# The last turn of the second mixer: where copies, subtractions, pair sums and one scaling stand, and which PSUM banks three products use

### What does this kernel compute?

```python
conv_in, z, xbc, dt_raw, g_conv, g_ssm = split(h @ w_in)
u = a_half * sigmoid(b_half)
u = causal_depthwise_conv(u, conv_dw_w, conv_dw_b)        # 31 taps
u = silu(layer_norm(u, conv_ln_w, conv_ln_b))
y_conv = u @ w_conv_out
xbc = silu(causal_depthwise_conv(xbc, ssm_conv_w, ssm_conv_b))   # 4 taps
y = ssd_chunked_scan(...) + d_skip * xs                   # 4 groups of 8 heads
y = y * silu(z)
yg = yg * rsqrt(mean(yg * yg, axis=-1) + eps)             # per group
y_ssm = (yg * ssm_norm_w) @ w_ssm_out
merged = sigmoid(g_conv) * y_conv + sigmoid(g_ssm) * y_ssm
return merged @ w_out
```

### What does the change do?

Five edits, all in the last turn:

1. Unit 58 leaves `TURN_UNITS`; POOL subtracts it. DVE's subtraction of unit 57 and `group_out(1)` move ahead of the short convolution of group 3.
2. ACT copies the upper halves of units 58 and 59 (and so waits for gates 0 and 1) ahead of the first SiLU pass, that of unit 60 ahead of the third pass. `mean_out(2)` moves between the first and second pass. The sigmoids of gates 0 and 1 move ahead of the eight squares.
3. POOL does all four pair sums behind the subtraction of unit 61, directly ahead of the other three variance adds. Before, two stood behind unit 59 and two behind unit 60.
4. PE does `ln_var` after `gate_conv(5)`, `new_state(3, 1)` and `turn_x(3, 2)`; before, it stood ahead of them.
5. `turn_x(3, 0)` takes the bank of `group_sum(2)`, and gate 7 takes the bank of `turn_x(3, 2)`. The rotation shifts with it.

```diff
-        TURN_UNITS += [MIX_FIRST + G_UNITS * NG + j for j in (1, 2)]
+        TURN_UNITS += [MIX_FIRST + G_UNITS * NG + 1]
...
-            turn_x(g, 0)
+            turn_x(g, 0, at[("group_sum", g - 1)])
             gate_conv(4)
             new_state(g, 0)
             turn_x(g, 1)
+            gate_conv(5)
+            new_state(g, 1)
+            turn_x(g, 2)
             out = take(("ln_var",), ("ln_log", 1))
             pe.wait_ge(*at_count("ln_added", KD - 1))
             mm(out[:, :], ones, ln_square[:, 0, :]).then_inc(S("ln_var_done"), 1)
-            gate_conv(5)
-            new_state(g, 1)
-            turn_x(g, 2)
             gate_conv(6)
             new_state(g, 2)
             turn_x(g, 3)
             all_acs(g, 0)
-            gate_conv(7)
+            gate_conv(7, at[("x_tok", g, 2)])
...
             squares(g - 1, 0, 1, 2, 3)
+            after("g_conv", 0)
+            after("g_conv", 1)
             xbc_silu(g, 0, 1)
-            after("g_conv", 0)
+            mean_out(g - 1)
             xbc_silu(g, 2, 3)
-            after("g_conv", 1)
+            after("g_conv", 2)
             xbc_silu(g, 4, 5)
-            mean_out(g - 1)
+            act.wait_ge(*at_count("group_added", 3 * (NG - 2) + 2))
+            for n in range(2):
+                gate_conv(n)
+            upper_through(at[("unit", "g_conv", 3)])
             for k in range(KD):
                 act.wait_ge(*at_count("ln_centred", k + 1))
                 act.activation(ln_square[:, k, :], conv_y[:, k, :], ACT.Square).then_inc(S("ln_square"), 1)
-            upper_through(at[("unit", "g_conv", 3)])
-            for n in range(4):
+            for n in range(2, 4):
                 gate_conv(n)
...
-                if G_UNITS * NG + 3 <= at_u <= G_UNITS * NG + 4:
-                    for i in range(2):
-                        add_ln_pair(2 * (at_u - G_UNITS * NG - 3) + i)
+                if at_u == G_UNITS * NG + 5:
+                    for i in range(KD // 2):
+                        add_ln_pair(i)
...
+                if g == NG - 2:
+                    turn_lower(TURN_UNITS[-1])
+                    group_out(g - 1)
                 for two in range(3):
                     ssm_conv(g + 1, two)
-                if g:
+                if 0 < g < NG - 2:
                     group_out(g - 1)
```

More of the change, by code:

```diff
@@ L2123, in b_and_c, with turn_x @@
                 last.then_inc(S("cb_done"), 1)
-            def turn_x(g, tt):
-                out = take(("x_tok", g, tt), ("x_tok", 7 * g + min(2 * tt + 2, 7)))
+            def turn_x(g, tt, b=None):
+                out = take(("x_tok", g, tt), ("x_tok", 7 * g + min(2 * tt + 2, 7)), b)
                 pe.wait_ge(*at_count("xbc", 6 * g + 6))
@@ L2238, in pe_mix2, with gate_conv @@
             conv_tiles = [(conv_hi_r[:, k, :], conv_y_r[:, k, :]) for k in range(KD)]
-            def gate_conv(n):
-                project(("g_conv", n), ("sig", n + 1), h_tiles, None, None)
+            def gate_conv(n, b=None):
+                project(("g_conv", n), ("sig", n + 1), h_tiles, None, None, b)
             def conv_out(n):
@@ L2623, in ssm_conv @@
                 for tap in range(3):
-                    if two == 0 and tap == 1:
+                    if two == 0 and tap == 1 and g < NG - 1:
                         turn_lower(TURN_UNITS[2 * g])
@@ L2632, in ssm_conv @@
                         dve.scalar_tensor_tensor(x, src, w, x, ALU.mult, ALU.add).then_inc(S("xbc_conv"), 1)
-                if two == 1:
+                if two == 1 and g < NG - 1:
                     turn_lower(TURN_UNITS[2 * g + 1])
```

### What does the profiler show before the change?

The page is one execution under the profiler, slowest core; times in us unless marked ns, Lnnn a source line. Parts: engine busy times, 40 slices in busy tenths (PEclk is TensorE's granted clock), DMA queues, the critical chain, the costliest instruction groups (busy, mean ns, idle before and its releaser), DMA issues. The chain is left out here.

```text
span 1759.8 us, 26709 instructions
## 1 busy us (share of the span) xinstructions
PE 1664.0 (95%) x10744; PEld 1257.8 (71%) x10744; DVE 959.7 (55%) x1380; ACT 612.7 (35%) x1074; POOL 771.7 (44%) x389
## 2 busy tenths in 40 slices
PE   6999999998997888999999999899999999999998
PEld 4878678877333335778787877678887688888887
DVE  6796988654111014768888989665567422222112
ACT  4342732633322215433555544755222311111000
POOL 0442166341110112233342434534455488888884
PEclk9999999999998999999999999999999999999999
DMA  8926234456999995222122222223656233333332
GB/s 308 340 106 168 84 111 147 170 206 236 390 421 425 424 422 236 84 90 84 60 85 71 85 72 72 60 69 123 245 220 234 73 99 100 100 97 96 97 106 72
DMA packets 69127, 294.38 MB, mean 167 GB/s; under 512 B 9475, under 2 KB 9475, under 8 KB 56592
## 3 DMA queue, kind: packets, MB, share of 16 engines
q1 hardware_dynamic: 63104, 277.94, 44.0%
q0 software_dynamic: 4320, 7.93, 1.2%
q10 hardware_dynamic: 1584, 6.82, 1.0%
HBM read 286.56 MB, written 18.09 MB: 173 GB/s over the span
## 5 line engine op out<-in xcount | busy, mean ns | idle before, releaser
L3819 POOL TENSOR_TENSOR lo_ring<-ring,hi_ring 128x1024 fp32r<-128x1024 f32 x80 | 208.7, 2611 | 283.2 <-ACT hi_ring L3029 281.0
L3088 PE MATMUL bank<-h_lo,hi_ring 128*128 128x512 f32 x648 | 253.9, 392 | 0.0
L3088 PE MATMUL bank<-arena 64*64 64x64 f32 (+7 forms) x1736 | 196.3, 362 | 33.9 <-DMA arena<-weights_dram 26.8
L3088 PE MATMUL bank<-mix_h_hi,lo_ring 128*128 128x512 f32 x576 | 225.9, 392 | 0.0
L3088 PEld LDWEIGHTS bank<-arena 128*64 128x64 f32 (+2 forms) x1736 | 99.1, 146 | 117.7 <-issue 108.7
L3088 PE MATMUL bank<-mix_h_hi,hi_ring 128*128 128x512 f32 x416 | 165.8, 398 | 6.6 <-DVE lo_ring L2640 3.5
L2620 DVE SCALAR_TENSOR_TENSOR arena<-bank,col,arena 128x511 f32<-128x511 f32 (+14 forms) x240 | 156.5, 725 | 0.0
L3029 ACT ACTIVATE hi_ring<-ring 128x1024 fp32r<-128x1024 f32 x86 | 91.3, 1063 | 145.0 <-PE bank L3088 145.0
L3088 PEld LDWEIGHTS bank<-h_lo,hi_ring 128*128 128x128 f32 x648 | 122.4, 189 | 25.8
L3088 PE MATMUL bank<-ffn_h_hi,lo_ring 128*128 128x512 f32 x352 | 137.1, 390 | 0.0
L3088 PEld LDWEIGHTS bank<-mix_h_hi,lo_ring 128*128 128x128 f32 x576 | 109.1, 189 | 22.2 <-issue 0.5
(11 more groups left out here) (492 smaller groups left out, 3931.2 us busy)
## 6 DMA issues: line engine op xcount, KB each, us to landing
ring<-weights_dram SPq DMA_DIRECT2D x200, 512.0 KB, 3.5
arena<-weights_dram SPq DMA_DIRECT2D x61, 1024.0 KB, 23.4
arena<-mod_weights_dram SPq DMA_DIRECT2D x54, 512.0 KB, 5.2
late<-mod_weights_dram SPq DMA_DIRECT2D x42, 512.0 KB, 4.3
ring<-weights_dram SPq DMA_DIRECT2D x15, 1024.0 KB, 25.6
hT<-weights_dram SPq DMA_DIRECT2D x10, 1024.0 KB, 27.1
late<-weights_dram SPq DMA_DIRECT2D x5, 1024.0 KB, 28.5
xT<-x_dram SPq DMA_DIRECT2D x4, 1024.0 KB, 6.0
```

The lines of the kernel that those rows point to most:

```text
L3088: return pe.matmul(out, lhsT, rhs, start=start, stop=stop, skip_group_check=True)
L3819: pool.tensor_tensor(ring_r[:, u % RING, :], ring[:, u % RING, :], hi_unit(u).bitcast(F32), ALU.subtract).then_inc(S("split"), 1)
```

### What were the times without the change?

| | us |
|---|---|
| median of three runs | 1767.19 (1764.75 to 1767.32) |
| the profiled execution, whole | 1761.58 |
| its span, first to last instruction | 1759.8 |
| PE busy in the span | 1664.0 (95%) |
| the last turn, up to the start of gate 7 | about 1080 to 1141 of the span |

### What did the forecast say?

A chain beside PE, ending in the sigmoid of gate 5, was taken to bound the kernel: gate 7 6.1 late, bank stop 1.6, clock 1.7, sum 9.4 us slower, 1776.6 us on the median; range 1768 to 1780.

### Did it help?

The edit hardly moved the run time (+0.36%).

The changed kernel takes 1771.23 us (median of 20 runs, 1765.81 to 1779.1) against 1766.46 of the kernel before, timed beside it: ratio 1.0036, 95% interval 1.0025 to 1.0048, so 4.4 to 8.5 us slower, 6.4 in the middle; the two medians alone are 4.8 apart, inside that interval. The forecast was 9.4 us slower. A second series gave 1.0050 (1.0033 to 1.0067). The profiled execution has a span of 1768.6 us where the kernel before had 1759.8.

What follows compares the result with a forecast made beforehand.

Steps and rivals of the forecast that it cites:

- the chain: Last turn: short convolution, SiLU, centring, squares, sums, `ln_var`, logarithm, SiLU passes, sigmoid of gate 5 set gate 7's start.
- both new bank waits: PE waits at `all_acs(3, 0)`'s second half for gate 5's sigmoid, and in `off(3, 0)` for gate 7's, 1.6 us.
- gate 7: On PE, gate 7 starts at 1146.9 instead of 1140.74, 6.1 us late.
- the bank stop: Last product of `off(3, 0)` takes gate 7's bank and waits for gate 7's own sigmoid: 1.6 us more.
- The clock: One fall of PE's clock behind the new long stop before `all_acs(3, 0)`'s second half: 1.7 us.
- Three subtractions at 2.11: POOL's subtractions of units 58, 59 and 60 each hold DVE's short convolution 2.11 us, 6.33 together.
- Rival 1: POOL's subtractions hardly meet the short convolution: +1.4 to +1.6, with a clock fall +3.3; chance 0.17.
- the convolution's 5.75: DVE's short convolution ends at 1108.97 instead of 1103.22, 5.75 us later; the logarithm 5.7 late.
- The seven adds behind unit 61: POOL's seven variance adds stand only behind unit 61's subtraction, at 1.30 each: 9.1 us, ending at 1129.5.
- Nothing behind it has slack: Behind the last turn PE works 73.18 of 73.30 us, so gate 7's start moves the kernel's end by as much.
- The stop before `turn_x(3, 0)`: PE waits there for the last SiLU row (1109.8), some 3.8 us, in place of 2.91.
- Rivals 2 and 3: The five adds release DVE too, 1764.4 us, chance 0.06; the chain does not end last, 1757.4, 0.07 with unseen causes.

Runs made afterwards that it cites:

- e3: The changed kernel with the subtraction of unit 58 back on DVE, behind the output sum and ahead of the short convolution; ratio 1.0038.
- e8: The kernel before with the first edit alone, and ACT's upper halves moved with it; ratio 1.0003.
- e7: The changed kernel with the four pair sums back behind unit 60's subtraction and `ln_var` back ahead of gate 5; ratio 1.0015.
- e4: The changed kernel with the four pair sums back behind unit 60's subtraction, ahead of unit 61's; ratio 1.0031.
- e1: The changed kernel with gate 7 unpinned, taking its bank from the rotation again; ratio 1.0039.
- e5: The changed kernel with `ln_var` back ahead of gate 5, banks kept; ratio 1.0052.
- gate7_again: The same kernel as e1, run once more beside the changed kernel on one chip; ratio 1.0025, median 1769.27 us.

### Why was the prediction right in kind and too large?

The sign, the chain, both new bank waits and the range held; the size, 9.4 against 5.4 in the trace and 6.4 timed, was too large by two terms of the sum, gate 7 and the bank stop, and one term, the clock, was too small. With these three set right the sum is 7.8; most of the rest of the way to 5.4 lies behind it, in the two later stops.

- **Three subtractions at 2.11: the mis-sized term.** Two held DVE, the third did not. The prediction's convolution ended at 1108.97; here it ended at 1110.32 - 3.33 = 1106.99, 2.0 earlier, and the logarithm came 2.4 earlier than forecast (+3.3 where +5.7 stood). The step that failed is "the one case in the rows cost the full 2.11 and DVE has no pause": a stream of DVE without a pause can also keep POOL out. Rival 1, with one or two held at "up to +6", was this case. The four output sums and unit 57's subtraction cost DVE, beside the five adds, 6.88 - 4 x 0.665 + 1.90 - 1.13 = 4.99 more than alone, where 4.81 was assumed.
- **Where the chain is delayed.** The prediction let the convolution's 5.75 run through to the logarithm. In the changed kernel it does: 0.99 there is 1.01 at the logarithm (e3). But this is so only with the sums and `ln_var` in their new places. In their old ones a convolution 3.7 later moves the logarithm by 0.24 (e8), and with these two undone the changed kernel's logarithm is on time (e7). The seven adds behind unit 61, which the prediction priced at 9.1, took 8.96 (1121.49 to 1130.45): that step was right, and it is the one that counts.
- **`ln_var` behind gate 5** was not seen as a cost at all. It costs only once the sums are early (e4), so the sum of the forecast was not hurt by it, but a reader who undoes the sums alone would be.
- **The bank stop**, 1.6 forecast, 1.47 measured, released by the sigmoid named. Without it the end comes 2.5 to 2.8 earlier (e1), of which 1.47 is the stop.
- **The clock**, 1.7 forecast: 2.20 in gate 7, and 0.56 in the two products ahead of it. The fall came behind the stop of 2.62, ahead of the long stop that the forecast put it behind.
- **"Nothing behind it has slack"** left out two stops. PE was busy 73.18 of 73.30 us there, but that stretch ended just ahead of a stop of 1.04 for POOL, and another of 1.58 stood 139 us later. Of both together 2.1 us are gone in the trace of the changed kernel; in that of e3, as late at `conv_out(0)` as +5.93, both stand. They go with the time of POOL's subtractions there, 4.45 or 2.68, not with how late gate 7 is. So this was no time to spare that a late gate 7 used up, and that the trace ends at 5.4 and not near 7.5 is luck as far as these runs show. What decides between the two times stays open.
- **The stops.** None before gates 1 and 2, as said. The stop before `turn_x(3, 0)` was 2.16, not 3.8, by the earlier convolution; the longest was before the second head product, as said. Rivals 2 and 3 are out: the adds held DVE as before, and the sigmoid of gate 5 came last.

The Trainium skill (SBUF — State Buffer, Who interferes with whom) calls the shared port an exclusive lock, and of DVE's two-port modes it says that the loser stands still for the whole instruction. The prediction carried this over to DVE's two-input instructions, and the rows of units 58 and 59 agree: DVE stood 2.1 us behind each. The page adds that the order of issue decides who blocks. The row of unit 60 does not agree: POOL's subtraction starts at 1108.13, three instructions of DVE that start later, 1108.26 to 1109.58, take their usual 0.74, and the subtraction takes 4.41 instead of 2.40, so it stood for about 2.0 us, over three instructions and not one.

### What carries over to other kernels?

Ask of each stop of the bounding engine whether a slower chain beside it is about to end; a stop ahead of that end is time to spare, and filling it (3.5 us here) buys nothing. When several edits lie on one chain, undo them together as well as singly, since either alone can hide the other; and look for the one resource, here a PSUM bank, through which the chain reaches the engine, because another bank made the same chain harmless.

### What did the runs show of the hardware?

- A subtraction of POOL beside DVE's unbroken run of two-input instructions went two ways in the same kernel: 2.83 and 2.53 us with one DVE instruction held to 2.9, or 4.41 us with DVE untouched until its run ended. Unit 60's took 4.40 to 4.43 in all eleven traces of the changed kernel and of those built on it. A later subtraction, at 1210.67 in the kernel before, took 4.45 in seven of the fourteen traces, while DVE's next instructions ran at their usual 0.68; in the other seven it took 2.68 and one instruction of DVE was held to 2.9. PE stopped 1.04 for it in the first seven alone. What decides which of them waits is not settled by these runs.
- Half clock follows PE's stops but is not their mirror: behind a stop of 2.62 and through one of 3.56 the granted clock was 0.50 over 10.20 us, and behind one of 8.70 (e5) the two products of `ln_var` took 2.05 instead of 1.10. Two executions of one kernel (e1 and gate7_again) differ: 5 and 8 of gate 7's 24 products ran at half clock.
- The same instruction, POOL's first add, starts anywhere from 1081.22 to 1090.59 in the fourteen traces, though the work ahead of it is the same in all. Two executions of one kernel that were 2.4 us apart there (6.6 for the other pair) agree within 0.4 us from there to the end.
